# A decoder step in float32: the loop over a pair's two sequences moved innermost in the sample attention

**Profile.** The page is one execution under the profiler, slowest core; times in us unless marked ns, Lnnn a source line. Parts: engine busy times, 40 slices in busy tenths (PEclk is TensorE's granted clock), DMA queues, the critical chain, the costliest instruction groups (busy, mean ns, idle before and its releaser), DMA issues.

```text
span 2818.5 us, 44745 instructions
## 1 busy us (share of the span) xinstructions
PE 2658.3 (94%) x18322; PEld 2484.3 (88%) x18322; DVE 928.5 (33%) x1558; ACT 826.6 (29%) x998; POOL 811.0 (29%) x206
## 2 busy tenths in 40 slices
PE   6999999897889999999999999998899799999997
PEld 6999999894589999999999999996355599999997
DVE  3211225785733211224321122212544432202234
ACT  4321223213114312223432223212343433312232
POOL 3333333220023333333333333331000033333332
PEclk9999999997789999999999999998877699999998
DMA  3222213310112122222222212323211022222122
GB/s 141 74 85 89 89 61 107 69 75 30 39 71 75 71 78 90 78 74 95 75 86 78 90 70 80 112 103 132 82 60 45 0 75 76 77 93 82 67 83 71
DMA packets 66891, 220.39 MB, mean 78 GB/s; under 512 B 14007, under 2 KB 31287, under 8 KB 51195
## 3 DMA queue, kind: packets, MB, share of 16 engines
q1 hardware_dynamic: 50448, 199.49, 20.3%
q10 hardware_dynamic: 16362, 19.81, 2.5%
HBM read 207.95 MB, written 11.33 MB: 78 GB/s over the span
## 4 chain that ended last, share of the span: by engine, by line
issue 53%; PE 31%; POOL 10%; DVE 3%; ACT 1%; POOLq 0%; DMA 0%; DVEq 0%; ACTq 0%
POOL wl L389 10%; PE ps L399 8%; PE ps L401 8%; PE ps L400 8%; PE ps L744 2%; PE ps L698 1%; PE ps L754 1%; DVE tiny L1658 1%; PE ps L673 0%; PE ps L721 0%; PE ps L720 0%; DVE rows L1652 0%; PE ps L765 0%; PE ps L775 0%; PE ps L719 0%
## 5 line engine op out<-in xcount | busy, mean ns | idle before, releaser
L389 POOL TENSOR_TENSOR wl<-raw,wr 128x2048 fp32r<-128x2048 f32 (+2 forms) x200 | 807.2, 4036 | 1978.7 <-ACT wr L806 1978.7
L399 PE MATMUL ps<-xr,wr 128*128 128x288 f32 x4096 | 1225.6, 299 | 14.6 <-DVE kT L1241 8.0
L400 PE MATMUL ps<-xl,wr 128*128 128x288 f32 x4096 | 1215.9, 297 | 0.0
L401 PE MATMUL ps<-xr,wl 128*128 128x288 f32 x4096 | 1211.4, 296 | 0.0
L399 PEld LDWEIGHTS ps<-xr,wr 128*128 128x128 f32 x4096 | 775.9, 189 | 18.6 <-issue 12.8
L401 PEld LDWEIGHTS ps<-xr,wl 128*128 128x128 f32 x4096 | 778.8, 190 | 0.0
L400 PEld LDWEIGHTS ps<-xl,wr 128*128 128x128 f32 x4096 | 777.0, 190 | 1.1
L806 ACT ACTIVATE wr<-raw 128x2048 fp32r<-128x2048 f32 (+1 forms) x200 | 351.8, 1759 | 369.6 <-PE ps L401 296.3
L400 PE MATMUL ps<-hl,wr 128*128 128x288 f32 x1408 | 415.3, 295 | 0.0
L401 PE MATMUL ps<-hr,wl 128*128 128x288 f32 x1408 | 415.0, 295 | 0.0
L399 PE MATMUL ps<-hr,wr 128*128 128x288 f32 x1408 | 413.2, 293 | 0.0
(11 more groups left out here) (305 smaller groups left out, 1757.5 us busy)
## 6 DMA issues: line engine op xcount, KB each, us to landing
raw<-in_up SPq DMA_DIRECT2D x88, 1024.0 KB, 4.8
raw<-in_down SPq DMA_DIRECT2D x32, 768.0 KB, 4.3
raw<-in_mixin SPq DMA_DIRECT2D x24, 1024.0 KB, 4.8
raw<-in_down SPq DMA_DIRECT2D x32, 640.0 KB, 3.8
raw<-in_ple SPq DMA_DIRECT2D x16, 640.0 KB, 3.8
raw<-in_mixout SPq DMA_DIRECT2D x8, 1024.0 KB, 4.9
kc<-in_kc SPq DMA_DIRECT2D x32, 256.0 KB, 3.5
vc<-in_vc SPq DMA_DIRECT2D x32, 256.0 KB, 3.6
```

The source lines that it names most:

```text
L389: e.tensor_tensor(wl[s][:, 0:p.width], raw[s][:, 0:p.width], wr[s][:, 0:p.width].bitcast(F32), ALU.subtract).then_inc(S(f"w_split{s}"), 1)
L399: e.matmul(out, wrt, xrt, start=first, stop=False)
L400: e.matmul(out, wrt, xlt, start=False, stop=False)
L401: return e.matmul(out, wlt, xrt, start=False, stop=last)
```

**Old kernel.**

| | before |
|---|---|
| time, median of 3 runs | 2809.83 us |
| the runs | 2806.58 to 2815.65 us |
| span of the profiled execution (an execution of its own) | 2818.5 us |
| mean granted TensorE clock in it | 0.943 |
| TensorE busy (matmuls) | 2658.3 us, 94% |
| TensorE weight loads busy | 2484.3 us, 88% |
| VectorE busy | 928.5 us, 33% |
| ScalarE busy | 826.6 us, 29% |
| GpSimd busy | 811.0 us, 29% |

**Computes.**

```python
def diff_attention(q, k, v, q_pos, k_pos, rel_bias, lam):      # 4 heads x 128, two halves of 64
    ...
    a = probs(q[..., :DH_C], k[..., :DH_C]) - lam * probs(q[..., DH_C:], k[..., DH_C:])
    return jnp.einsum('bhts,bhse->bhte', a, v)

def stick_breaking(q, k, v, q_pos, k_pos):                     # 8 heads x 64
    z = jnp.einsum('bhtd,bhsd->bhts', q, k) * (q.shape[-1] ** -0.5)
    ...
    return jnp.einsum('bhts,bhse->bhte', weights, v)

def odd_mixer(hn, past, W, j, layer):
    ...
        keys = tuple(jnp.concatenate([pk.astype(r.dtype), r], axis=1) for pk, r in zip(past, new_rows))
    ...
        oc = diff_fn(qc_, q_pos)
        os_ = sb_fn(qs_, q_pos)
```

**Change tried.** The two sequences of a pair alternate within each head of the scores, within the mask matmul of kind 1, and within each key block of the values. Before, all matmuls of sequence 0 came first and then all of sequence 1. The number, shapes, operands and results of the matmuls stay the same.

```diff
                 if i == SAMPLES:
                     bank = score_bank(u, 0)
-                    for b in range(2):
-                        r = slice(64 * b, 64 * b + 64)
-                        for hh_ in range(HEADS):
+                    own = [slice(64 * b, 64 * b + 64) for b in range(2)]
+                    for hh_ in range(HEADS):
+                        for b, r in enumerate(own):
                             e.matmul(ps[r, bank, 0:PAST], qbd[:, b, hh_ * 64:(hh_ + 1) * 64],
                                      kc[job % 2][:, b, hh_, :, :].rearrange("p g s -> p (g s)"),
                                      start=hh_ == 0, stop=hh_ == HEADS - 1)
-                        if kind:
-
+                    if kind:
+                        for r in own:
                             e.matmul(ps[r, bank, PAST:KEYS], C("ident")[:, r], C("sneg", hh * SMP, (hh + 1) * SMP),
                                      start=True, stop=False)
-                        for hh_ in range(HEADS):
+                    for hh_ in range(HEADS):
+                        for b, r in enumerate(own):
                             mm = e.matmul(ps[r, bank, PAST:KEYS], qbd[:, b, hh_ * 64:(hh_ + 1) * 64],
                                           ok[kind][:, hh_, SEQ:T], start=hh_ == 0 and kind == 0,
                                           stop=hh_ == HEADS - 1)
...
                     n, pitch = (64, P) if kind else (32, 64)
-                    for b in range(2):
-                        for g in range(NPG + 1):
+                    for g in range(NPG + 1):
+                        for b in range(2):
                             r = P if g < NPG else SMP
                             o = g * pitch + b * n
                             mm = e.matmul(ps[b * n:(b + 1) * n, bank, :], rt[0:r, o:o + n],
```

**After the run.** Run time went down by 1.5%.

| | before | after |
|---|---|---|
| time, median | 2808.27 us (4 runs, 2806.58 to 2815.65) | 2770.43 us (4 runs, 2759.96 to 2772.21) |
| ratio | | 0.9851, 95% interval 0.9832 to 0.9870 |
| profiled execution: its time, its span | not recorded, 2818.5 us | 2772.21 us, 2770.4 us |
| mean granted TensorE clock | 0.943 | 0.946 |
| TensorE busy | 2658.3 us, 94% | 2610.1 us, 94% |

A fourth run of the kernel before, at 2806.72 us, moved its median from 2809.83 to 2808.27 us. The kernel is 38 us faster by the medians and 42 us by the ratio. That is 1.5%, against a forecast of 24 us. The median lies inside the forecast range; the time that the ratio gives, 0.9851 x 2810 = 2768 us, lies on its lower edge.

What follows compares the result with a forecast made beforehand. TensorE was taken to bound the kernel where the change acts, through the sample matmuls. About 30 us saved over eight jobs, less 6 us for new waits, left 24 us off 2810: 2786 us, between 2768 and 2804 us.

Steps and rivals of the forecast that it cites:

- The mechanism of the forecast: Sample matmuls of the odd layer's attention: neighbours writing different output partitions use different array columns and overlap; about 30 us over eight jobs.
- The forecast read this from the kernel before: Where the two sequences' scores meet: second's first past-key record starts at 1996.87 us, three new-key records of the first still to start.
- The first step that failed: Scores: the small new-key records, about 0.07 us each, seem bound by their weight loads and should gain little.
- The second: Values of a job: if every pair overlaps, the 12 value records take the time of 6 to 8.
- The forecast savings of 3.6 and 4 us a job: Sample jobs: 14.1 us falls to 10.5 us in the first half, 12 to 8 us in the second.
- The third: Attention: softmax chains of VectorE and ScalarE follow TensorE closely in some steps; 6 us taken off for new waits.
- The fourth: Sample jobs: if the clock rises at the same moment as before, shorter values push scores into the slow stretch; no separate size.
- The rival of the forecast: Sample matmuls: columns don't run together, each of 352 records exposes a 0.13 us weight load; 2856 us; chance of slower 0.04.

**Why the prediction was right in kind and too small.**

The kernel took 2770.4 us where 2786 was forecast; it gained 38 us by medians (42 by the ratio) instead of 24. The mechanism of the forecast held; four of its terms were too small, all on the same side: the saved time of the matmuls (7 to 8 us, the first and second step below), waits that didn't come (6 us) and the clock (3 to 5 us). A record, below, is half a float32 matmul of the source, as the profile shows it.

**The main cause, shown.** Matmuls of the two sequences write different columns of the array and now run at the same time. The 12 value records of a job take 4.46 us instead of 9.78; at full clock, with the mean clock of each stretch (0.62 and 0.56), that is 2.8 us instead of 5.5. Its 16 past-key records take 1.78 us instead of two runs of about 1.8. With the new order kept but both sequences in the same columns the overlap was gone: the 12 value records took 8.24 us at a mean clock of 0.65 and the 16 past-key records 3.51 us, and the kernel took 2805.2 us against 2810.0. The forecast read this from the kernel before, at the place where the scores of one sequence end and those of the other begin: there the second sequence's first record starts before three records of the first that precede it in the program. That step was right.

The Trainium skill, "TensorEngine Tiling (Array Packing)", section "Key Properties", says that tiles can execute weight loads and matmuls in parallel and that a change of tiling mode drains the engine. The traces agree with the first in that two records start within 0.04 us. They agree with the second in that nothing passed the matmuls over the 64 rows of the new keys where these stood between the sequences' matmuls over 128 rows: the 12 value records of such a job took 5.5 us of full clock, against 2.8. The Trainium skill, "TensorE: Matmul & The Clock Gate", Part 3, section "The mechanism", says under "What overlaps and what doesn't" that matmuls start strictly in program order. Here the measurement decides against it: with the past-key records in blocks of eight of one sequence, the ninth record starts together with the fifth, 0.92 us after the first.

**The first step that failed: the new-key records would gain little**, being bound by their weight loads. They and their weight loads overlap as the others do. All 16 take 0.63 us in the kernel after; eight of one sequence alone took 0.63 us before. That is some 0.5 us a job at full clock, about 4 us over eight jobs.

**The second: the 12 value records of a job would take the time of 6 to 8.** A slot, the time from one such record's start to the next of the same sequence, is 0.43 us at full clock. The forecast savings of 3.6 and 4 us a job answer to about 7 slots, one too many. They take 6: a job's values are 2.8 us of full clock, which is six slots and 0.2 us for the change from 128 to 64 rows and the first start. That is another 3 us or so at full clock. With only the values reordered, full-clock time in the attention fell by 20 us, which is 6 records of 0.43 us in each of eight jobs.

**The third: 6 us off for new waits**, because the softmax chains of VectorE and ScalarE would hold TensorE up. There are none. TensorE idles 42.7 us in the attention before and 42.4 us after. The waits in front of a job's values are the same too, 3.11 us in one and in the other: they end with a ScalarE copy at the end of a chain of softmax work (ScalarE works from 1968.33 to 1971.36 us in the kernel after, with one gap of 0.51 us for VectorE), and that chain started earlier as TensorE did.

**The fourth: the clock would rise at the same moment of a job as before**, so that a job of the first half saves 3.6 us and one of the second 4. A job cycle here runs from the first values of one sample job to those of the next. Over the four job cycles of the first half the mean clock rose from 0.81 to 0.86 and a cycle fell from 28.0 to 21.2 us. Over three of the second half it fell from 0.74 to 0.70, and a cycle went from 44.9 to 40.7 us. Taken as work, length times clock, the two halves save the same, 4.5 and 4.8 us a job. Over the whole attention the time at half clock went from about 155 to 145 us. Assuming it constant was a fair mean, worth some 5 us, but wrong in each half.

The terms add up: 24 forecast, 6 for waits that didn't come, 7 to 8 for work under-sized, and 3 to 5 for less time at half clock give 41 us. The attention shrank by 41.4 us between the two profiles.

**The rival of the forecast** said that each call exposes a weight load and the kernel ends at 2856 us. The overlap of the matmuls above is against it. Loads go in pairs too: with both parts changed the load engine's busy time in the attention fell from 143.7 to 131.5 us.

**What neither saw.** Alternation isn't needed. With the values ordered in two runs of four records, first one sequence, then the other, and the matmuls over the 64 new-key rows behind both, the kernel took 2785.6 us; with true alternation of the values alone it took 2784.4 us. And the parts don't add: with only the values reordered the kernel gained 26 us and with only the scores 26 us, with both 38 to 42. The records themselves do add, some 20.6 us for the values and 16 us for the scores against 36 for both. What doesn't add is the rest: with the scores alone TensorE idled 46.6 us of the attention instead of 42.7, and the mean clock went from 0.75 to 0.78, which gave back some 14 us (half of the 29 us fewer at half clock). Why the clock settled there isn't shown.

**What to carry to other kernels.**

Where small matmuls write at most 64 output partitions, place two independent streams in different column groups and keep them near each other in the program, all with the same number of rows: in this kernel runs of up to four records a stream overlap in full, runs of eight overlap by half, and a matmul of another row count between them stops the overlap. A float32 matmul of the source counts as two such records. Size such a change by counting slots at full clock from the distance of starts, and the clock apart from it, as a mean over the whole stage. Don't add up gains of parts measured alone while the clock moves between its two levels.

**What the runs showed of the hardware that was not expected.**

- TensorE starts matmuls out of program order across column groups, up to four records ahead: with the past-key records of the two sequences in blocks of eight the 5th and the 9th start together, with blocks of four the 1st and the 5th. With blocks of eight the 9th did not start with the 4th, five places ahead of it.
- Very short float32 matmuls, 64 columns of output by 64 streamed, still pair: 16 records in 0.63 us, with their 16 weight loads in 0.71 us.
- The granted clock in the attention had mean values of 0.73 to 0.81 over these kernels, without following the amount of work: the kernel with the new order but both sequences in the same columns, so with all records serial, and with six more matmuls ahead of the attention, had the highest, 0.81, against 0.75 before. Its attention was 14 us shorter (295.2 against 309.2 us) for no less work. The cause is open; no run here isolates it.
